# Projection stage: linear attention's preparation spread over the token-major jobs

**Profile.** One profiled execution on the slowest core, in us unless ns is written; L12 is line 12 of the kernel. 1 busy time (PEld: TensorE's weight loads), 2 busy tenths in 40 slices (PEclk: granted clock), 3 DMA queues, 4 the chain that ended last, 5 costly groups with the idle time before them and its releaser, 6 DMA issues. The chain is left out here.

```text
span 1696.3 us, 25723 instructions; the slowest of 8 cores (1688.9 to 1696.3 us)
## 1 busy us (share of the span) xinstructions
PE 1397.4 (82%) x10452; PEld 1278.0 (75%) x10452; DVE 732.5 (43%) x1447; ACT 553.2 (33%) x1039; POOL 276.1 (16%) x324
## 2 busy tenths in 40 slices
PE   3588699999588836966879999999998894777968
PEld 2366699999366633645779999999998894667968
DVE  3436731110355411564676444446436551643421
ACT  3225321110254412223444333334434441433310
POOL 0001420002100001011231111111334121311100
PEclk9798789999599878987989999999999898888989
DMA  9311372215866279747412222224555445716984
GB/s 301 107 38 35 116 210 77 76 59 163 245 218 187 70 222 289 231 144 236 125 63 88 84 85 85 84 84 128 176 159 129 128 149 153 200 36 185 305 289 146
DMA packets 110389, 250.35 MB, mean 148 GB/s; under 512 B 10944, under 2 KB 59488, under 8 KB 110144
## 3 DMA queue, kind: packets, MB, share of 16 engines
q1 hardware_dynamic: 78288, 184.31, 35.9%
q10 hardware_dynamic: 23920, 35.65, 6.7%
q0 software_dynamic: 8064, 28.75, 5.4%
HBM read 220.44 MB, written 28.24 MB: 147 GB/s over the span
## 5 line engine op out<-in xcount | busy, mean ns | idle before, releaser
L2867 PE MATMUL body_ps<-body_region,body_w_hi 128*128 128x388 f32 (+1 forms) x2496 | 529.6, 318 | 33.9 <-DVE body_region L2986 12.9
L2867 PEld LDWEIGHTS body_ps<-body_region,body_w_hi 128*128 128x128 f32 x2496 | 411.4, 194 | 39.3 <-issue 14.9
L2867 PE MATMUL body_ps<-body_region,body_w_lo 128*128 128x388 f32 (+1 forms) x1248 | 349.2, 317 | 0.0
L2867 PEld LDWEIGHTS body_ps<-body_region,body_w_lo 128*128 128x128 f32 x1248 | 221.9, 194 | 0.0
L2982 DVE TENSOR_TENSOR body_w_lo<-body_w_raw,body_w_hi 128x1024 fp32r<-128x1024 f32 (+1 forms) x124 | 150.9, 1219 | 106.3 <-ACT body_w_hi L2889 106.1
L1631 PE MATMUL proj_ps<-proj_mem 128*128 128x256 f32 (+2 forms) x696 | 135.8, 363 | 50.8 <-DVE proj_mem L1701 25.6
L1686 PE MATMUL proj_ps<-proj_mem 128*128 128x256 f32 x1440 | 172.9, 283 | 0.0
L1686 PEld LDWEIGHTS proj_ps<-proj_mem 128*128 128x128 f32 x1440 | 172.9, 192 | 0.0
L1631 PEld LDWEIGHTS proj_ps<-proj_mem 128*128 128x128 f32 x696 | 124.8, 220 | 63.3 <-issue 22.0
L2889 ACT ACTIVATE body_w_hi<-body_w_raw 128x1024 fp32r<-128x1024 f32 (+1 forms) x124 | 127.4, 1028 | 101.5 <-PE body_ps L2867 73.9
L3096 DVE SCALAR_TENSOR_TENSOR body_wide<-body_ps,pcol,body_wide 128x387 f32<-128x387 f32 (+1 forms) x176 | 87.1, 546 | 140.0 <-ACT body_wide L2962 139.4
(11 more groups left out here) (307 smaller groups left out, 1787.9 us busy)
## 6 DMA issues: line engine op xcount, KB each, us to landing
body_w_raw<-in_w_up SPq DMA_DIRECT2D x52, 512.0 KB, 3.6
ring<-in_w_up SPq DMA_DIRECT2D x44, 512.0 KB, 5.4
gla_w_mod<-in_w_mod ACTq DMA_DIRECT2D x14, 1536.0 KB, 8.4
body_w_raw<-in_w_dn SPq DMA_DIRECT2D x32, 512.0 KB, 3.7
proj_raw_mem<-in_w_p SPq DMA_DIRECT2D x25, 512.0 KB, 5.3
na_w_mod<-in_w_mod ACTq DMA_DIRECT2D x8, 1536.0 KB, 11.0
ring<-in_w_dn SPq DMA_DIRECT2D x16, 704.0 KB, 6.5
na_bias<-in_na_bias SPq DMA_DIRECT2D x8, 1280.0 KB, 13.3
```

The source lines that it names most:

```text
L2867: m = pe.matmul(at(j, s), wt[n % CUTS][:, w], h[s][:, K, :], start=(K == 0 and i == 0), stop=(K == kt - 1 and i == 2))
```

**Starting point.**

| | before |
|---|---|
| time, median of 3 | 1701.48 us |
| profiled execution | 1698.11 us |
| its span, slowest core | 1696.3 us (all cores 1688.9 to 1696.3) |
| PE busy | 1397.4 us (82%) |
| PE weight loads | 1278.0 us (75%) |
| DVE (VectorE) busy | 732.5 us (43%) |
| ACT (ScalarE) busy | 553.2 us (33%) |
| POOL (GpSimd) busy | 276.1 us (16%) |
| granted TensorE clock by core | 0.905 to 0.910 |

**Computes.**

```python
hl = modulate(rmsnorm(xl, g_mix_pre[i]), m_l[0], m_l[1])

def project_na_gla(h, w_in, wa2, ba):
    ...
    qa, ka, va, qb, kb, vb, rb, z_fwd, z_bwd = jnp.split(h @ w_in, cuts, axis=-1)
    la = (gk(gla_log_decay(z_fwd, wa2[0], ba[0])), gk(gla_log_decay(z_bwd, wa2[1], ba[1])))
    ...

def gla_log_decay(z_low, w2, b):
    z = z_low.astype(jnp.float32) @ w2.astype(jnp.float32) + b.astype(jnp.float32)
    return jax.nn.log_sigmoid(z) / GLA_TAU

def gla_chunked(q, k, v, log_a, s0, with_output):
    b = jnp.cumsum(blk(log_a), axis=2)
    d_state = jnp.einsum('bnchd,bnchv->bnhdv', kc * jnp.exp(b_last - b), vc)
    decay = jnp.exp(b_last[:, :, 0])
    ...
    qt = blk(q) * jnp.exp(b)
    kt = kc * jnp.exp(-b)
```

**Patch.** The list of jobs gets a new order: the na_query and gate jobs go behind the token-major jobs, in the list and in the packed weights. The far sums and the decays, keys and stores of the four low blocks are attached to token-major jobs 0 to 7, in front of or behind the evacuation. The region that held two sets of cut token-major weights is then in use for that preparation, so the token-major jobs take the two places that the earlier chunks used: a set lies in two halves of four blocks each, the loop over blocks goes outside the one over token tiles, a new semaphore (half_mm) tells that the first half was used for the last time, and the next set's first half is cut then, its second half after the job. The na_query and gate jobs cut into four places of the old region. At the start of the stage the third modulation product goes ahead of block 0, the fourth behind block 0, and the cuts of chunks 1 and 2 move back behind blocks of the activations. The semaphore for the preparation's stores is split in two. The gather of the neighbourhood rows is issued after the store of the first short job instead of the ninth token-major one.

```diff
@@ -1342,12 +1342,12 @@
 
 
 LOW = 2 * KW // P
-A_JOBS = [("z", 0), ("key", 0), ("key", 1)] + [("low", n) for n in range(LOW)] + [("query", c) for c in range(KW // P)] \
-    + [("na_query", c) for c in range(NAW // P)] + [("gate", c) for c in range(VW // P)]
+A_JOBS = [("z", 0), ("key", 0), ("key", 1)] + [("low", n) for n in range(LOW)] + [("query", c) for c in range(KW // P)]
+NEAR_JOBS = [("na_query", c) for c in range(NAW // P)] + [("gate", c) for c in range(VW // P)]
 SETS, SET_COLS = 6, 256
 HALF_TILES = TOK // P // 2
 KV_JOBS = [("rows", (s, h)) for s in range(SETS) for h in range(2)]
-P_JOBS = A_JOBS + KV_JOBS
+P_JOBS = A_JOBS + KV_JOBS + NEAR_JOBS
 CHUNKED = [j for j, (kind, _) in enumerate(A_JOBS) if kind != "low"]
 
 
@@ -1360,24 +1360,29 @@
     NEAR_SEGS = [(0, WIN_OFF, NEAR, 0), (512, WIN, CTXN, NEAR)]
     ALL_SEGS = [(s * 512, a, b - a, a) for s, (a, b, _) in enumerate(S_A)]
 
-    chunk_job = CHUNKED + [first_rows + 2 * s for s in range(SETS) for _ in range(2)]
+    first_near = first_rows + len(KV_JOBS)
+    chunk_job = CHUNKED + [first_rows + 2 * s for s in range(SETS) for _ in range(2)] + list(range(first_near, J))
     C = len(chunk_job)
-    N_IN = len(CHUNKED)
+    N_IN, N_NEAR = len(CHUNKED), len(CHUNKED) + 2 * SETS
     chunks_of = lambda j: [c for c in range(C) if chunk_job[c] == j]
-    place_of = {0: 0, 1: 1, 2: 2, 3: 0, 4: 1, 5: 2}
-    place_of.update({c: c % 2 for c in range(6, N_IN)})
-    before_in_place = {c: max(x for x in range(c) if place_of[x] == place_of[c]) for c in range(3, N_IN)}
-    split_at = {2: [3], 3: [4], 4: [5]}
-    for c in range(6, C):
-        j = chunk_job[c] - 1 - (c >= N_IN and (c - N_IN) % 2 == 0)
-        split_at.setdefault(j, []).append(c)
+    place_of = [0, 1, 2, 0, 1] + [0, 1] * SETS + [3 + n % 4 for n in range(J - first_near)]
+    split_before, split_after = {}, {}
+    for c, at in ((3, 2), (4, 3)):
+        split_before.setdefault(at, []).append(c)
+    for half in range(2):
+        split_before.setdefault(first_rows - 1, []).append(N_IN + half)
+    for s in range(1, SETS):
+        split_before.setdefault(first_rows + 2 * s - 1, []).append(N_IN + 2 * s)
+        split_after.setdefault(first_rows + 2 * s - 1, []).append(N_IN + 2 * s + 1)
+    for c in range(N_NEAR, C):
+        split_before.setdefault(max(chunk_job[c] - 2, first_near - 2), []).append(c)
 
     stored_jobs = [j for j in range(J) if kind[j] in ("na_query", "gate", "rows")]
     store_no = {j: m for m, j in enumerate(stored_jobs)}
     by_act = [kind[j] in ("z", "key", "low", "query") or (j in store_no and store_no[j] % 2 == 0) for j in range(J)]
     by_dve = [kind[j] == "low" or (j in store_no and store_no[j] % 2 == 1) for j in range(J)]
-    far_at = {7: [0, 1], 8: [2, 3]}
-    near_at = {9 + n: n for n in range(LOW)}
+    far_at = {first_rows + n: n for n in range(LOW)}
+    near_at = {first_rows + LOW + n: n for n in range(LOW)}
 
     with ExitStack() as ctx:
         sb, pb, sem = sbuf(nc, ctx), psum(nc, ctx), sems(nc, net, "proj")
...
@@ -1451,25 +1455,27 @@
                 eng.wait_ge(stored[m % 4], base[m % 4] + 16 * (m // 4))
 
         def cut_of(c):
-            if c < N_IN:
-                hi, lo = in_cut[place_of[c]]
-                return hi, lo
-            s, half = divmod(c - N_IN, 2)
-            hi, lo = set_cut[s % 2]
-            return hi[:, half * 1024:(half + 1) * 1024], lo[:, half * 1024:(half + 1) * 1024]
+            return cuts[place_of[c]]
 
         def place_free(eng, c):
 
             if c == 0:
                 eng.wait_ge(product, 2)
-            elif 3 <= c < N_IN:
-                eng.wait_ge(mm, chunk_job[before_in_place[c]] + 1)
-            elif N_IN <= c < N_IN + 4:
+            elif c in (3, 4):
+                eng.wait_ge(mm, chunk_job[c - 3] + 1)
+            elif N_IN <= c < N_IN + 2:
+                eng.wait_ge(mm, chunk_job[3 + c - N_IN] + 1)
+            elif N_IN + 2 <= c < N_NEAR:
+                if (c - N_IN) % 2:
+                    eng.wait_ge(mm, chunk_job[c])
+                else:
+                    eng.wait_ge(half_mm, chunk_job[c] - first_rows)
+            elif N_NEAR <= c < N_NEAR + 4:
                 eng.wait_ge(kt_s, LOW)
                 eng.wait_ge(kd_s, LOW)
                 eng.wait_ge(qt_s, LOW)
-            elif c >= N_IN + 4:
-                eng.wait_ge(mm, chunk_job[c - 4] + 2)
+            elif c >= N_NEAR + 4:
+                eng.wait_ge(mm, chunk_job[c - 4] + 1)
 
         g_rows = lambda what, n: net.g_d[(what * LOW + n) * P:(what * LOW + n + 1) * P, :]
 
...
@@ -1500,11 +1506,9 @@
                 sp.wait_ge(product, 1)
                 for d in range(2):
                     sp.dma_start(wa[32 * d:32 * d + RANK, :], net.gla_wa2[0, d]).then_inc(wa_in, 16)
-                for c in range(3, 6):
-                    load_chunk(c)
                 sp.wait_ge(lo_s, KD)
                 sp.dma_start(mask, net.gla_mask_d[0:1, :].to_broadcast([P, WIN + 2 * OUT_TOK])).then_inc(mask_in, 16)
-                for c in range(6, C):
+                for c in range(3, C):
                     load_chunk(c)
 
             @block.scalar
...
@@ -1556,17 +1560,22 @@
                 mod_copy(0)
                 mod_copy(1)
                 split(0)
+                high(0)
                 split(1)
-                high(0)
-                split(2)
+                mod_copy(2)
                 high(1)
-                mod_copy(2)
                 high(2)
                 mod_copy(3)
-                for d in range(3, KD):
+                high(3)
+                split(2)
+                for d in range(4, KD):
                     high(d)
                 for j in range(J):
-                    for c in split_at.get(j, []):
+                    if j in far_at:
+                        far_exps(far_at[j])
+                    if j in near_at:
+                        decays(near_at[j])
+                    for c in split_before.get(j, []):
                         split(c)
                     if by_act[j]:
                         act.wait_ge(mm, j + 1)
...
@@ -1647,6 +1654,7 @@
                 mod_products(1)
                 mod_turns(1)
                 pe.wait_ge(root_s, 2)
+                mod_products(2)
                 for K in range(KD):
                     pe.wait_ge(lo_s, K + 1)
                     for j in (0, 1):
@@ -1655,12 +1663,10 @@
                         m = products(j, K, *cut_of(j), K)
                         if K == KD - 1:
                             m.then_inc(mm, 1)
-                    if K == 1:
-                        mod_products(2)
-                    if K == 2:
+                    if K == 0:
                         mod_turns(2)
                         mod_products(3)
-                    if K == 3:
+                    if K == 1:
                         mod_turns(3)
                 for j in range(2, J):
                     evacuated(pe, j - 2)
@@ -1676,15 +1682,19 @@
                         m.then_inc(mm, 1)
                     elif kind[j] == "rows":
                         s, half = P_JOBS[j][1]
-                        pe.wait_ge(wlo, N_IN + 2 * s + 2)
-                        w_hi, w_lo = set_cut[s % 2]
-                        for i in range(HALF_TILES):
-                            t = half * HALF_TILES + i
-                            for K in range(KD):
-                                w = slice(K * SET_COLS, (K + 1) * SET_COLS)
+                        for K in range(KD):
+                            c, at_k = N_IN + 2 * s + K // 4, K % 4
+                            if at_k == 0:
+                                pe.wait_ge(wlo, c + 1)
+                            w_hi, w_lo = cut_of(c)
+                            w = slice(at_k * SET_COLS, (at_k + 1) * SET_COLS)
+                            for i in range(HALF_TILES):
+                                t = half * HALF_TILES + i
                                 for n, (h, wt) in enumerate(((h_hi, w_hi), (h_hi, w_lo), (h_lo, w_hi))):
                                     m = pe.matmul(ps[j % 2][:, i * SET_COLS:(i + 1) * SET_COLS], h[:, K, t * P:(t + 1) * P], wt[:, w],
-                                                  start=(K == 0 and n == 0), stop=(K == KD - 1 and n == 2))
+                                                  start=(K == 0 and n == 0 and i % 2 == 0), stop=(K == KD - 1 and n == 2), skip_group_check=True)
+                            if K == 3:
+                                m.then_inc(half_mm, 1)
                         m.then_inc(mm, 1)
                     else:
                         c = chunks_of(j)[0]
...
@@ -1800,25 +1814,29 @@
                 dve.wait_ge(root_s, 2)
                 normalise(0)
                 low(0)
-                low(1)
                 normalise(1)
                 low_part(0)
+                low(1)
                 normalise(2)
                 low_part(1)
-                low(2)
+                mod_sums(2)
                 normalise(3)
                 low_part(2)
```

(99 more changed lines are left out.)

**Forecast.** TensorE was taken to bound the projection stage except where it stands still. Gains of 15 (start), 1 (low jobs) and 28 (channel-major jobs) less 2 us gave 42 us, so 1660 us, range 1646 to 1680.

**After the run.** The kernel now needs 3.7% less time.

The changed kernel takes 1642.70 us (median of 4 runs) where the kernel before takes 1710.03 us beside it (1701.48 us in its first three runs). The ratio is 0.9625, with a 95% interval of 0.9525 to 0.9725: faster by 3.8%. Some executions of either kernel run several per cent slower with a lower granted clock on some cores; the ratios leave these out, so the ratio is the figure to use. In a second measurement it was 0.9606 (0.9578 to 0.9634).

A forecast was written before the change was run, and what follows sets the result against it.

The forecast's parts named there:

- both places of the gain: Projection stage: TensorE stands still long enough to matter at the start and in the channel-major jobs; the change works on both.
- two large terms: Minus 15 us at the start of the stage and 28 us back in the channel-major jobs.
- Start of the stage: First two jobs: blocks 4 to 7 start late through waits for chunk 2's cut and late modulation; minus 15 us.
- four blocks and two modulation products still need about 29 of the 44 us: Start: four blocks of 5.88 us and two products under 3 us need about 29 us; the rest is waiting.
- The low jobs, which lose a cut: Low jobs in the projection stage: they lose a cut between them, worth one more us.
- Channel-major jobs: Ten jobs need 78 us but take 107.7; 30 go to cut waits and a lower clock, 28 expected back.
- 7.79 us as what a job needs without waits: Channel-major jobs: each of the ten needs 7.79 us (23.36 for three), 78 us together.
- Allowances of 4 us: Only 28 of 30 us expected back, and 2 us added once for first token-major cuts awaiting query job and log-decays.
- Token-major jobs: VectorE is busy 20 of 173 us, ScalarE 16, so moved work fits; later set changes should show nothing.
- The strongest way to a slower kernel: Five set changes: sums, decays and stores delay each cut 12 us beyond its room; 60 us lost, 1720 us; slower 0.03.

**Why the prediction was wrong in its size.**

The forecast was a gain of 42 us, to 1660 us, with a range of 1646 to 1680; the kernel took 1642.7 us. The direction and both places of the gain were right, and so was the size of the waits that would go. The sum was too small, and its two large terms were mis-sized mainly for one reason: the matmuls between the waits were priced as long as they were before, or nearly so. Where the waits disappear, the granted clock rises, and those matmuls get shorter as well.

The main cause of the measured outcome is idle time of TensorE in the projection stage that is no longer there, 46 us of it, and matmuls that run at a higher granted clock because of that, 14 us less for the same work; together the next stage's first matmul starts 60.5 us earlier (370.18 instead of 430.67 on the slowest cores, 58.6 us by the mean of the eight cores). It has two parts that act alone and add up. With the order of the start changed alone, the next stage began 27.0 us earlier (25.0 by the means); with the jobs and the preparation moved alone, 33.1 us (32.1). In the time of the whole kernel the parts gave 25 and 31 us and the whole 64 and 67 in two measurements; the difference of some 10 us, with intervals of 5 to 17 us either way on these figures, is not explained. The terms, one by one, on the slowest cores:

- **Start of the stage: forecast 15 us, measured 23.0.** The first two jobs run in blocks, one for each of eight slices of the activations, and from block 0 to block 4 they took 44.3 us. Moving the cut of chunk 2 behind later blocks, and the third modulation product ahead of block 0, was to take out the waits, and it did: 16.8 us of idle time there became 1.6, which is the forecast's 15, and the product cost no wait. The step that failed is that four blocks and two modulation products still need about 29 of the 44 us. It is 20.6 us, 1.6 us of waits included: the four blocks take 16.6 us instead of 23.0, and one product of 1.9 us is no longer between them, which the change itself had moved ahead of them. That the clock sets the blocks' length was shown by filling the gaps of the kernel before with extra matmuls: with the cuts and their order unchanged, those blocks took 3.8 us. In 57 to 95 us of the kernel before the granted clock is 0.79, a mean over 2.4 and 1.2 GHz; the changed kernel has 1.00 in 57 to 72, and the filled one 0.96 in 57 to 95. The Trainium skill says in "TensorE: Matmul & The Clock Gate", section "What's actually happening", that the clock is throttled by default and that activity releases it. For these blocks the traces agree: 3.8 us with the gaps filled, and up to 6.5 with them open.
- **The low jobs, which lose a cut: forecast 1 us, measured 0.** They take 14.33 us before and after. Instead 2.1 us were won ahead of them, where blocks 4 to 7 and the key job took 28.40 instead of 30.53 us, without a wait in either kernel: the clock again.
- **Channel-major jobs: forecast 28 less 2 us, measured 33.3** (107.74 us before; 17.30 for the two query jobs and 57.12 for the eight short ones after). The mechanism was right: the cuts stood behind the preparation in the in-order streams of ScalarE and VectorE. Waits of 25.6 us became 0.3, and the matmuls took 8 us less. With the short jobs cut only one job ahead into two places, as before, they still ran without a wait (57.57 us), so the moved preparation did it, not the larger number of places. The prediction named the lower clock (0.84) here, but the mis-sized step is 7.79 us as what a job needs without waits. It was read where the granted clock was 0.91; at 1.00 a job takes 7.14 us, which for eight jobs makes 5 of the missing 7 us. Allowances of 4 us weren't needed (token-major weights came 0.32 us late, not 2), while the two query jobs took 16.98 us, 1.4 more than the forecast had for them.
- **Token-major jobs: forecast no cost, measured none in the changed kernel** (172.87 us, 172.95 before). It takes the two halves to have that: with the weights held once and both halves cut only when the set is done, the stretch took 195.0 us, 14 us of it waits and 7 the clock that fell behind them. On the chip on which the parts were timed, the stretch took 174.7 us with the preparation beside it and 173.4 without (means of eight cores), with no wait in it but a lower clock in places; whether that is a cost of the preparation stays open.
- **Not in the sum:** the handover to the next stage is 8.15 instead of 10.12 us. The last job is now a short one, and its evacuation takes VectorE 0.90 instead of 1.49 us, which is the only part of it that the trace names.

The strongest way to a slower kernel, preparation that delays the cut at each change of sets by 12 us, didn't come about: not one of the five changes of sets shows a wait of TensorE, and even with the early half taken away each wait was 2.81 us only, with up to 2.9 us of slower matmuls behind it. The range was too narrow at its lower end because, beyond the 7.79 us of a job, nothing in it let the work itself get shorter.

**What to carry to other kernels.**

When a change closes gaps on TensorE, price the matmuls on both sides of each gap anew: take their length from a stretch with a granted clock of 1.00, and not from the stretch that is to be repaired. Before moving work away from an engine that looks busy, look at what stands ahead of the late instruction in its in-order stream: here ScalarE was idle for most of the 13.5 us in which TensorE waited for its cut, because what stood ahead of the cut waited for VectorE, which was busy for 12.46 of 14 us. Neither needed less work; the cure was the place of the work, beside a stretch in which TensorE has all it needs. If buffers must shrink for that, splitting one in halves, each refilled while the other is in use, brought no wait here, and refilling it whole cost some 21 us.

**What the hardware showed beyond that.**

- With the weights held once and cut only when a set was done, a wait of 2.81 us was enough to bring the granted clock down: 0.57 in the 4 us behind it, and 1.7 us more for a set of 28.8 us, at four of five changes (29.02 us at the fifth). On another core it was three of five, with 2.9 us more at one of them.
- A granted clock below full was seen without idle time. In the changed kernel the low jobs (float32 matmuls that use 16 rows) kept PE busy for 15.00 of 15 us by the profile, and the granted clock was 0.62 there; the two query jobs behind them took 16.98 us where two such jobs at 1.00 take 14.28. Which property of those matmuls does it wasn't tried.
- Moving 83 us of busy time (43 of VectorE, 20 of ScalarE, 20 of GpSimd) beside the token-major jobs left TensorE's 1440 matmuls as fast as they were, 0.120 us each. In the run with the jobs and the preparation moved alone, on core 6, the granted clock was 0.94 in 30 us of that stretch, with PE busy for all 30; the cause wasn't tried.
